# The expert stage as a pipeline of slots: u and v rows gathered in turn, all v rows on TensorE, the choice in pieces between dot products

**Trace summary.** The page is one execution under the profiler, slowest core; times in us unless marked ns, Lnnn a source line. Parts: engine busy times, 40 slices in busy tenths (PEclk is TensorE's granted clock), DMA queues, the critical chain, the costliest instruction groups (busy, mean ns, idle before and its releaser), DMA issues.

```text
span 5761.1 us, 46831 instructions
## 1 busy us (share of the span) xinstructions
PE 2905.1 (50%) x9946; PEld 1602.0 (28%) x9946; DVE 3611.8 (63%) x7646; ACT 530.8 (9%) x1177; POOL 2821.3 (49%) x2543
## 2 busy tenths in 40 slices
PE   6999878999998966003304305204205114115024
PEld 1455476744446755001101102002002001002011
DVE  0111255611114889778878778778788788787764
ACT  0111123400001110000001000000000001000000
POOL 0000000000002655576777776777776777777775
PEclk8999975899999988556657657657557557557567
DMA  8111134120015877889999899899899999999887
GB/s 295 64 45 52 55 99 149 40 93 35 25 75 198 290 280 273 305 314 343 329 330 334 317 332 330 318 335 335 308 336 329 330 324 329 321 348 335 304 316 284
DMA packets 426871, 1419.46 MB, mean 246 GB/s; under 512 B 48540, under 2 KB 77724, under 8 KB 424608
## 3 DMA queue, kind: packets, MB, share of 16 engines
q0 software_dynamic: 334384, 1216.50, 59.1%
q1 hardware_dynamic: 82616, 192.68, 9.5%
q10 hardware_dynamic: 9792, 9.44, 0.5%
HBM read 1363.47 MB, written 54.97 MB: 246 GB/s over the span
## 4 chain that ended last, share of the span: by engine, by line
issue 21%; POOL 17%; DMA 9%; PE 7%; DVE 3%; POOLq 1%; ACT 0%; DVEq 0%; another core or an unknown queue 0%; ACTq 0%; SPq 0%
POOL ex_ring_u L1923 11%; PE ex_ps L1952 7%; DMA ex_ring_v<-in_peer_v,ex_idx_v 6%; POOL ex_ring_v L1923 5%; DMA ex_ring_u<-in_peer_u,ex_idx_u 3%; DVE ex_ring_u L2034 1%; POOL ex_idx_u L1915 0%; POOLq L1921 0%; POOLq L1922 0%; POOL ex_idx_v L1915 0%; DMA ex_gate<-s_mod 0%; DVE ex_acc L2050 0%; POOLq L1930 0%; ACT ex_square L1968 0%
## 5 line engine op out<-in xcount | busy, mean ns | idle before, releaser
L1952 PE MATMUL ex_ps<-ex_ring_v,ex_diag 128*128 128x512 f32 x1536 | 822.2, 699 | 2427.2 <-DMA ex_ring_v<-in_peer_v,ex_idx_v 2220.1
L1923 POOL DMA_INDIRECT ex_ring_u<-in_peer_u,ex_idx_u x1024 | 1266.0, 1236 | 357.8 <-issue 303.6
L2034 DVE SCALAR_TENSOR_TENSOR ex_ring_u<-ex_ring_u,ex_h 128x1024 f32<-128x1024 f32 x1024 | 1240.2, 1226 | 307.2 <-DMA ex_ring_u<-in_peer_u,ex_idx_u 286.7
L1923 POOL DMA_INDIRECT ex_ring_v<-in_peer_v,ex_idx_v x1024 | 1131.3, 1105 | 359.6 <-issue 303.9
L1952 PEld LDWEIGHTS ex_ps<-ex_ring_v,ex_diag 128*128 128x128 f32 x1536 | 341.0, 227 | 2913.7 <-DMA ex_ring_v<-in_peer_v,ex_idx_v 2276.3
L2050 DVE SCALAR_TENSOR_TENSOR ex_acc<-ex_ring_v,ex_wts,ex_acc 128x1024 f32<-128x1024 f32 x640 | 812.4, 1286 | 243.0 <-DMA ex_ring_v<-in_peer_v,ex_idx_v 173.6
L1292 PE MATMUL mg_ps_g<-big,mg_ht 128*128 128x512 f32 x864 | 381.9, 595 | 11.3 <-DMA mg_yt<-s_yt 11.3
L379 PE MATMUL pj_ps_z<-big,pj_ht 128*128 128x512 f32 (+2 forms) x1008 | 366.2, 522 | 8.0 <-DMA big<-in_w_in 7.3
L1338 DVE TENSOR_TENSOR mg_gsum<-mg_ps_g,mg_bm 128x512 f32<-128x512 f32 x54 | 37.3, 691 | 469.9 <-PE mg_ps_g L1292 469.9
L1630 PE MATMUL rt_ps_q<-rt_h2t,big 128*128 128x128 f32 x2304 | 277.1, 282 | 24.1 <-issue 14.3
L1547 POOL MEMSET rt_half<- 128x1 f32 x1 | 0.1, 98 | 587.5 <-POOLq L1212 587.5
(11 more groups left out here) (331 smaller groups left out, 3419.6 us busy)
## 6 DMA issues: line engine op xcount, KB each, us to landing
mo_w<-in_w_ada SPq DMA_DIRECT2D x12, 2048.0 KB
ex_ring_u<-in_peer_u,ex_idx_u POOLq DMA_INDIRECT x1024
ex_ring_v<-in_peer_v,ex_idx_v POOLq DMA_INDIRECT x1024
big<-in_w_merge SPq DMA_DIRECT2D x8, 1536.0 KB, 22.3
ml_qkt<-s_qkt SPq DMA_DIRECT2D x18, 512.0 KB, 3.6
s_sc<-rt_sc ACTq DMA_DIRECT2D x36, 256.0 KB
big<-in_w_in SPq DMA_DIRECT2D x8, 1032.0 KB, 12.5
big<-in_w_peer_q SPq DMA_DIRECT2D x2, 4096.0 KB, 13.9
```

Source lines behind the costliest of these rows:

```text
L1923: nc.gpsimd.indirect_dma_start(ring[:, k, :], None, table[0], bass.IndirectOffsetOnAxis(ap=idx[b][:, k:k + 1], axis=0)).then_inc(arrived[k ...
L1952: mm = nc.tensor.matmul(ps[:, b, :], diag[:, j, :], ring_v[:, ND + j, b * 512:(b + 1) * 512], start=False, stop=False)
L2034: nc.vector.scalar_tensor_tensor(out=ring_u[:, k, :], in0=ring_u[:, k, :], scalar=1.0, in1=h2[u][:], op0=ALU.mult, op1=ALU.mult, accum_out ...
```

**Old kernel.**

| | us |
|---|---|
| median of 3 executions | 5719.67 |
| lowest, highest | 5700.13, 5721.75 |
| profiled execution, span from first to last instruction | 5761.1 |
| expert stage in it, from about 2392 to the end | 3369 |
| VectorE, GpSimd, TensorE busy in the span | 3611.8, 2821.3, 2905.1 |
| rows gathered in `experts` | 1024 u, 1024 v |

**Reference program.**

```python
s = jnp.einsum('thpd,hpkd->thpk', q, keys)
v1, i1 = lax.top_k(s[:, :, 0], PEER_TOPK)
v2, i2 = lax.top_k(s[:, :, 1], PEER_TOPK)
cand = (v1[..., :, None] + v2[..., None, :]).reshape(T, PEER_HEADS, PEER_TOPK * PEER_TOPK)
vs, ic = lax.top_k(cand, PEER_TOPK)
...
act = jax.nn.gelu(jnp.einsum('tkd,td->tk', u_tab[ii], xi))
return jnp.einsum('tk,tkd->td', (gi * act).astype(x.dtype), v_tab[ii])
```

**Change tried.**

`experts` is rewritten as a pipeline of slots. In slot s (1 to 9) the u rows of tile s and the v rows of tile s - 1 are processed together; slot 1 has no v rows and slot 9 no u rows. In each of the 8 turns of a slot GpSimd copies both index groups, issues 16 u gathers and then 16 v gathers, and waits for free ring buffers in blocks of CH = 4. All 16 v rows of a group go through diagonals on ScalarE and matmuls on TensorE; VectorE adds none. VectorE does the 16 dot products of a turn, and before the first and after each one it does one of the 17 pieces of the choice for the next tile (`PiecePicker`, the same operations as `Picker`). The dot products' second operand is no longer `h2` in SBUF but `near`, a copy that ScalarE makes of it in PSUM (double buffered). The PSUM sum and the weights are double buffered too, one tile's sum is finished (`finish_tile`) one slot later, after the next tile's weights, and the scores come by head (0.131 MB) into two buffers. In the diff the parts after the buffers belong, in this order, to GpSimd, TensorE, ScalarE and VectorE.

```diff
-    ND = 10
-    NPE = R - ND
+    CH = 4
...
-        h2 = [sb(f"ex_h2{u}", [P, D]) for u in range(2)]
+        h2 = sb("ex_h2", [P, D])
-        diag = sb("ex_diag", [P, NPE, P])
+        diag = sb("ex_diag", [P, R, P])
-        picker = Picker(nc, sb, "ex_pk", keep.iota)
+        picker = PiecePicker(nc, sb, "ex_pk", keep.iota)
+        near = [ctx.enter_context(nc.psum_tensor(f"ex_near{p}", [P, 2, 512], F32))[:].rearrange("p b n -> p (b n)") for p in range(2)]
+        ps = [ctx.enter_context(nc.psum_tensor(f"ex_ps{p}", [P, 2, 512], F32)) for p in range(2)]
...
+            def slot(s, p, has_u=True, has_v=True):
                 with pool.Fori(0, NG // 2) as g2:
                     for b in range(2):
...
+                        if has_u:
+                            pool.wait_ge(picked, at_u + 1)
+                            pool.wait_ge(used_u, at_u * R + CH)
+                            nc.gpsimd.tensor_copy(idx_u[b][:], cols(keep.ids, g2 * (2 * R) + (half_of(p) + b * R), R)).then_inc(copied_u, 1)
+                        if has_v:
+                            pool.wait_ge(used_v, at_v * R + CH)
+                            nc.gpsimd.tensor_copy(idx_v[b][:], cols(keep.ids, g2 * (2 * R) + (half_of(1 - p) + b * R), R)).then_inc(copied_v, 1)
+                            pool.wait_ge(copied_v, at_v + 1)
...
+                        for k in range(R if has_u else 0):
+                            if k > 0 and k % CH == 0:
+                                pool.wait_ge(used_u, at_u * R + (k + CH))
+                            gather(T["peer_u"], ring_u, idx_u, b, k, u_in)
+                        for k in range(R if has_v else 0):
+                            if k > 0 and k % CH == 0:
+                                pool.wait_ge(used_v, at_v * R + (k + CH))
+                            gather(T["peer_v"], ring_v, idx_v, b, k, v_in)
...
+            def slot(s, p):
+                acc = ps[1 - p]
+                    pe.wait_ge(x2_done, s - 1)
...
+                    for k in range(R):
+                        pe.wait_ge(diag_done, q * R + (k + 1))
+                        pe.wait_ge(v_in[k], 16 * q + 16)
+                        for b in range(2):
+                            mm = nc.tensor.matmul(acc[:, b, :], diag[:, k, :], ring_v[:, k, b * 512:(b + 1) * 512], start=False, stop=False)
+                        mm.then_inc(used_v, 1)
...
+            def bring_near(t, p):
+                act.wait_ge(h2_in, 16 * t)
+                    act.wait_ge(dots_done, t - 2)
+                nc.scalar.copy(near[p], h2[:]).then_inc(near_set, 1)
...
+            def slot(s, p):
+                bring_near(s + 1, 1 - p)
+                diagonals(s, p)
+                gelus(s)
+                act.wait_ge(ex_in, s)
+                exponentials(1 - p)
+                root(s - 1)
...
+            def rows(s, p, choose):
+                        if choose:
+                                dve.wait_ge(copied_v, (s - 2) * NG + g2 * 2 + (b + 1))
+                            dve.wait_ge(head_in[b], ((s - 1) * (NG // 2) + g2) * 16 + 16)
+                            piece(0)
+                        for k in range(R):
+                            dve.wait_ge(u_in[k], 16 * at + 16)
+                            nc.vector.scalar_tensor_tensor(out=ring_u[:, k, :], in0=ring_u[:, k, :], scalar=1.0, in1=near[p], op0=ALU.mult, op1=ALU.mult,
+                                                           accum_out=cols(dots, g * R + k, 1)).then_inc(used_u, 1)
+                            if choose:
+                                piece(k + 1)
...
+            def slot(s, p, choose=True):
+                rows(s, p, choose)
+                weigh(s, p)
+                finish_tile(s - 1, 1 - p)
```

More of the change, by code:

```diff
@@ L1854, in experts, with middle, load_h2, load_x1 @@
         block = ctx.enter_context(nc.Block())
[L1856 to L1865, removed]
+        MID = (LAT - 2) // 2
+        def middle(eng, slot):
+            with eng.Fori(0, MID) as i:
+                for a in range(2):
+                    slot(2 * i + (2 + a), a)
+        half_of = lambda p: p * PICKS
         @block.sync
         def _(sp):
[L1869 to L1879, removed]
+            def load_h2(t):
+                if not (isinstance(t, int) and t == 1):
+                    sp.wait_ge(near_set, t - 1)
+                sp.dma_start(h2[:], row(T["h2"], t)).then_inc(h2_in, 16)
+            def load_x1(t):
+                if not is_first(t):
+                    sp.wait_ge(x2_done, t + 1)
+                sp.dma_start(x1[:], row(T["x1"], t)).then_inc(x1_in, 16)
+            def load_head(n, b):
+                if not isinstance(n, int) or n >= 2:
+                    sp.wait_ge(picked, n + (NG - 1))
+                sp.dma_start(heads[:, b].rearrange("p a n -> p (a n)"),
+                             row(T["sc"].rearrange("t h p n -> (t h) p n"), n + 2 * NG)).then_inc(head_in[b], 16)
             y_lat = T["y_sample"][0].rearrange("(t p) d -> t p d", p=P)
@@ L1907, in _, with gather @@
             nc.gpsimd.memset(zero[:], 0.0).then_inc(zero_set, 1)
[L1909 to L1924, removed]
+            def gather(table, ring, idx, b, k, arrived):
+                nc.gpsimd.indirect_dma_start(ring[:, k, :], None, table[0], bass.IndirectOffsetOnAxis(
+                    ap=idx[b][:, k:k + 1], axis=0)).then_inc(arrived[k], 16)
@@ L1936, in _ @@
+            slot(1, 1, has_v=False)
+            middle(pool, slot)
+            slot(LAT, 0)
+            slot(LAT + 1, 1, has_u=False)
         @block.tensor
@@ L1992, in _ @@
+            middle(act, slot)
+            diagonals(LAT, 0)
+            gelus(LAT)
+            root(LAT - 1)
+            diagonals(LAT + 1, 1)
+            root(LAT)
         @block.vector
@@ L2069, in _ @@
+            weigh(1, 1)
+            PER = 3 + 5
+            with dve.Fori(0, MID) as i:
                 s_.enter(i, 2 * PER)
-                for u in range(2):
-                    tile(2 * i + (1 + u), u, i + u)
-            s_.leave(LAT // 2 - 1)
-            for u in range(2):
-                tile(LAT - 1 + u, u, LAT // 2 - 1 + u)
+                for a in range(2):
+                    slot(2 * i + (2 + a), a)
+            s_.leave(MID)
+            slot(LAT, 0, choose=False)
+            finish_tile(LAT, 0)
```

258 lines of the change are left out of this document (153 added, 105 removed).

**Effect.** New time over old: 0.913, so faster.

The changed kernel takes 5235.7 us (median of 4 executions, 5183.5 to 5274.0); the kernel before, beside it, takes 5709.9 us (5697.9 to 5721.8). By these medians it is 474 us less, against 482 predicted. One of the four executions, that of 5274.0, counts as slow, and the ratio compares the fast ones alone: 5213.8 to 5709.9, or 0.913, with a 95% interval of 0.907 to 0.919, which is 496 us less. The profiled execution has a span of 5212.1 us and a time of its own of 5213.8.

A forecast was written before the change was run, and what follows sets the result against it. GpSimd was taken as the old bound, its gathers held by VectorE. Afterwards slot 1, 55 pairs at 42.5 us, slot 9 and the end reach 5279, 482 under the 5761.1 span; 5719.7 less 482 gives 5238 us, range 5150 to 5450.

The forecast's parts named there:

- slot 1, per turn: VectorE sets the pace with only u rows: 16 dot products at 1.14 us and 10.8 us of choice, 29.1 us.
- a pair, 55 of them: Slots 2 to 8: 16 u and 16 v rows, 42.0 us by the DMA at 407 GB/s, taken as 42.5.
- slot 9 on TensorE: Last slot, only v rows, TensorE sets the pace: 128 rows at 1.7 us plus 2, 220 us.
- Case A: Whole kernel: gathers are no longer held back, GpSimd and DMA share the bound; 5238 us, chance 0.62.
- The lock: Old expert stage: a gather beside back-to-back dot products waits for VectorE, 2.29 us a row with issue instead of 1.24.
- rival B: The DMA does not hold 407 GB/s for long: 45 to 47 us per pair, 5431 us in all, chance 0.19.
- the estimate of 5530: Time in us if the HBM limit of about 358 GB/s per core held, with 47.8 us per pair.
- rival D: TensorE stays at the lower clock in v bursts: 54.6 us per pair, 6132 us in all, chance 0.04.
- The choice in slot 1: VectorE's choice steps between dot products: 10.8 us a turn, which interleaving might shorten or lengthen.
- No wait of GpSimd for TensorE: Sign of being right: GpSimd's ring waits of 123.3 and 48.0 us go, buffers being wanted about 20 us after filling.
- A bound on GpSimd of 41.1 us a pair: GpSimd's own time: 32 rows at 1.24 us, 1.0 for copies and restart, 0.45 for remaining holds.
- the high end of 5450: Top of the forecast range in us, taken from a slower DMA with 47 us per pair.

**Why the prediction was right.**

The terms, each with its measured value; times are from the span's start.

| step | predicted | measured |
|---|---|---|
| slot 1, per turn | 29.1 | 25.15 |
| end of first pair's v issues | 2683 | 2646.7 |
| a pair, 55 of them | 42.5 | 41.9 |
| end of slot 8's issues | 5021 | 4949.3 |
| TensorE's end of slot 8 | 5040 | 4971.4 |
| its next v row | 5047 | 4977.2 |
| slot 9 on TensorE | 220 | 224.3 |
| end | 5279 | 5212.1 |

The copies on GpSimd that mark the steps:

```profile
2602.30 0.20 POOL L2005 COPY ex_idx_v<-ids 128x16 uint32 x1
...
2646.66 0.21 POOL L2002 COPY ex_idx_u<-ids 128x16 uint32 x1
...
4949.25 0.20 POOL L2005 COPY ex_idx_v<-ids 128x16 uint32 x1 [0.40 <-PE ex_ps L2044]
...
5151.87 0.19 POOL L2005 COPY ex_idx_v<-ids 128x16 uint32 x1 [1.64 <-PE ex_ps L2044]
```

**What held.** Case A, by its own mechanism: the run with `near` back in SBUF and the old kernel with `near` in PSUM show it from both sides. The lock went with the operand in PSUM, and the form with `accum_out` behaved as the plain form of the earlier trace rows had. The DMA held the rate of its 32 us burst, against rival B: a pair in slot 8 takes 40.96 us, and 16.777 MB in that are 409.6 GB/s. The Trainium skill, "HBM Reference", section "Specifications (TRN2)", says that a core which streams alone goes well above the share of 358 GB/s that I had cited; with 409 the trace agrees, and the estimate of 5530 by the share alone was the wrong one to make for one core. TensorE's granted clock, 0.50 in slot 1, was 0.84 and 0.85 over whole slots and 1.00 in slot 9, against rival D. A slow v row at the head of a burst, and TensorE's end of the kernel, came as priced:

```profile
4971.43 1.23 DVE L2121 TENSOR_TENSOR ex_x<-ex_ps,ex_gate 128x1024 f32<-128x1024 f32 x1 [30.87 <-PE ex_ps L2047]
...
4976.62 5.07 ACT L2081 ACTIVATE ex_diag<-ident,ex_wts 128x128 f32<-128x128 f32 x17
...
4977.15 5.39 PE L2044 MATMUL ex_ps<-ex_ring_v,ex_diag 128*128 128x512 f32 x6 [4.04 <-ACT ex_diag L2081]
```
```profile
5199.53 1.88 PE L2047 MATMUL ex_ps<-ex_gfin,ex_zero 128*128 128x512 f32 x4
...
5201.45 1.23 DVE L2121 TENSOR_TENSOR ex_x<-ex_ps,ex_gate 128x1024 f32<-128x1024 f32 x1 [222.66 <-PE ex_ps L2047]
```

From TensorE's end of slot 8 (4971.4) to its next v row are 5.8 us, where 7 were said; then 224.3 to its end at 5201.4; then 10.7 to the end of the span, where 11.8 were left of the 13.1 of the earlier trace rows.

**What was mis-sized.** Two terms, both too large. *The choice in slot 1* was charged as the whole 10.8 us of the earlier trace rows a turn. Cut into pieces between dot products it costs 25.15 - 16 x 1.14 = 6.9 us, since a step no longer waits for the one before it; eight turns are 32 us. The prediction named the shortening and took nothing for it. *The pair* was taken at 42.5 for imperfect meshing and is 41.9; 55 pairs are 35 us. So the span came 67 us lower than the 5279 worked out; what is left in the other steps (the first dot product at 2419.7 instead of 2424.5, slot 9 at 224.3 instead of 220) cancels.

**What was wrong.** "No wait of GpSimd for TensorE": there are 104 us. 69 of them are in slot 9 and follow from the prediction's own words that TensorE sets the pace there; that sign of being right should have left slot 9 out. These are not harmless: giving VectorE a quarter of slot 9's rows took 53 us off. The 35 us in slots 2 to 8 are at the v index copy. The reason given, that a buffer is wanted 20 us after it was filled, does not hold there: the copy stands ahead of the u gathers, and it waits for the first four v rows of the turn before, the last of which was asked for 12 gathers, or 15 us, earlier. Rows land some 10 us after their issue, and TensorE then needs 3.8 us for the first and 1.7 for each of the others. These waits are harmless, as the kernel with CH = 1 shows: they are the time by which GpSimd is ahead of the DMA. A bound on GpSimd of 41.1 us a pair was near: the median of 42.5 with memsets, less their 1.24, is 41.3.

Two readings were too strong. Not every gather beside back-to-back dot products takes 1.99 us: 51 of 59 do in the trace of before, and the other 8 take 1.1. Of all 1024 u gathers only 107 take 1.9 us or more, 110 us of the 303 above the minimum; the others were held by what was left of one instruction. And the high end of 5450 is not what case B gives at 47 us a pair: 5238 + 55 x 4.5 is 5486.

**Why the median still hit within 3 us.** The two over-large terms make 67 us, and the median does not show them. The saving in the spans is 549 us, that in the medians 474. The profiled execution of before is 51 us above the median of its kernel, that of the changed kernel 24 below it: 51 + 24 are the difference of 75. The changed kernel's stage repeats (2819.4, 2817.5), so what made the profile of before long is likely in its stage: its fastest execution here took 5697.9 us, and with the shortest work ahead of any profile, 2363 us, a stage of 3369 would not fit in it. No second profile of before is at hand, and this stays open. The mechanism and the size are right; the hit within 3 us is luck, two errors that cancel, and by the ratio of 0.913 the saving is 496 us and not 474.

**What to carry to other kernels.**

Before reordering a pipeline around a slow issuing engine, look at the longest and the shortest form of its instruction and at what VectorE runs beside each: here one ScalarE copy per tile into PSUM and one constant were worth 536 of 549 us. A pipeline of slots gains in each slot and pays at its ends; price the first and last slot by their own bound, and give the engine that idles there a share of the work. A total of waits says little before it is split by stage: here a third of GpSimd's waits for TensorE cost nothing, because GpSimd was ahead of the DMA, and the rest lay in the one slot where TensorE set the pace.

**What the runs showed of the hardware.**

- The 16 DMA engines, fed by gathers of 4 KB rows, hold 400 to 410 GB/s for 2.3 ms on one core, and bytes added from another engine's queue neither lower nor raise it (408).
- The period of GpSimd's gathers and VectorE's instructions can lock. At 1.24 us of its own against dot products 1.14 apart, a held gather took 1.99 us and came round every second dot product. In full this is rare, 107 of 1024 u gathers; with all the shorter holds, a u gather took 296 ns more than the minimum at the mean (1236 to 940) in the old order and 214 in the new one with `near` in SBUF.
- The Trainium skill, "SBUF — State Buffer", section "Who interferes with whom", says that a VectorE instruction with two SBUF inputs contends with a GpSimd instruction that reads SBUF. By that rule, the trace agrees: from the kernel before to the same with one operand in PSUM, u gathers went from 1236 to 947 ns.
- Reading the second operand from PSUM cost VectorE nothing: 1211 ns for a dot product against 1226.
